# The output projection of the recurrent mixer: four token blocks instead of two taken between the last head's levels

## The diff under test

- The early units now are all four blocks of slabs 0 to 2, 24 units in place of 12. Two are issued at each even step from 0 to 18, and four at steps 26 to 29, behind the matmul that sums the squares of the last head's output. Before, one was issued at each even step from 2 to 18, two at step 20 and one at step 21.
- The first half's sums lie in banks 6, 7, 2, 3 and the second half's in 0, 1, 4, 5. Blocks 2 and 3 go first. Products 8 and 9 of the last head go to banks 0 and 1 in place of 2 and 3, and wait for the picks of levels that used these banks.
- Slab 3 is also split ahead: its high part at the start of the last head on ScalarE, its low part on VectorE behind level 6. `tok_pe` skips slabs 0 to 2 of the first half, and the splits that follow run four slabs ahead in place of three.

```diff
-                self.ahead = 3 if early else 2
+                self.ahead = (4 if len(early) == SB else 3) if early else 2
...
-            tok_products(pe, o, 0, k, t, b)
+            mm = tok_products(pe, o, 0, k, t, b)
+            if t == 1 and len(o.early) == SB and b == o.early[-1]:
+                mm.then_inc(w_used, 1)
...
                     if half == 0 and k == last:
                         ready(pe, True)
+                    if half == 0 and k < last and len(o.early) == SB:
+                        continue
...
-            if 2 <= l < 8:
+            if 2 <= l < 8 or tail and l >= 8:
                 pe.wait_ge(g.picked, 8 * j + l - 1)
...
             if n == 0:
+                pe.wait_ge(hg.v_ready, HG)
+                pe.wait_ge(hg.far_ready, 2 * (HG - 1))
+                pe.wait_ge(hg.o_ready, HG - 2)
+            if n == 4:
                 pe.wait_ge(hg.vs_ready, HG)
                 pe.wait_ge(hg.G_ready, HG)
-                pe.wait_ge(hg.o_ready, HG - 2)
-            k, rest = divmod(n, 4)
-            b, t = divmod(rest, 2)
+            k, rest = divmod(n, 8)
+            b, t = o_hg.early[rest // 2], rest % 2
             tok_early(pe, o_hg, k, t, b)
...
-                if not proj and c % 2 == 0 and 2 <= c <= 20:
-                    hgrn_out_early(pe, c // 2 - 1)
-                if not proj and c in (20, 21):
-                    hgrn_out_early(pe, c - 10)
+                if not proj and c % 2 == 0 and c <= 18:
+                    hgrn_out_early(pe, c)
+                    hgrn_out_early(pe, c + 1)
+                if not proj and 26 <= c < 30:
+                    hgrn_out_early(pe, c - 6)
...
             if not proj:
                 split_hi(act, ph, HG - 1, 6)
+                split_hi(act, ph, HG - 1, 7)
...
+                if not proj and l == 6:
+                    split_lo(dve, ph, HG - 1, 7)
...
-        o_hg = Tok(PH["hgrn_out"], hg.oh, hg.ol, "layer", "lnmg0", "lnmb0", [6, 7, 0, 1, 2, 3, 4, 5], (0, 1))
+        o_hg = Tok(PH["hgrn_out"], hg.oh, hg.ol, "layer", "lnmg0", "lnmb0", [6, 7, 2, 3, 0, 1, 4, 5], (2, 3, 0, 1),
+                   [6, 7, 2, 3, 0, 1, 4, 5])
```

More of the change, by code:

```diff
@@ L519, in program, with __init__ @@
         class Tok(Out):
-            def __init__(self, ph, mh, ml, norm, g, b, banks, early=()):
+            def __init__(self, ph, mh, ml, norm, g, b, banks, early=(), sums=SUM_BANK):
                 self.ph, self.mh, self.ml = ph, mh, ml
-                self.norm, self.g, self.b, self.banks, self.early = norm, g, b, banks, early
-                self.ahead = 3 if early else 2
+                self.norm, self.g, self.b, self.banks, self.early, self.sums = norm, g, b, banks, early, sums
+                self.ahead = (4 if len(early) == SB else 3) if early else 2
                 self.slabs = len(ph.slots) if ph.iters == 2 else len(ph.slots) // 2
@@ L566, in bank_read @@
             def bank_read(self, bank):
-                return self.added(max(SUM_BANK.index(bank) + 1, SB))
+                return self.added(max(self.sums.index(bank) + 1, SB))
             def second_read(self):
@@ L587, in splits @@
                             self.loop_split(split, eng, half, c, k)
-                for k in range(2 * self.rounds, self.slabs - (self.ahead if half else 0)):
+                for k in range(2 * self.rounds, self.slabs - (min(self.ahead, self.slabs) if half else 0)):
                     split(eng, self.ph, *self.at(half, k + self.ahead))
@@ L610, in tok_products @@
             w = slice(t * S, (t + 1) * S)
-            return products(pe, ps[:, SUM_BANK[4 * half + b], :], o.mh[acts], o.ml[acts], wh[slot][:, w],
+            return products(pe, ps[:, o.sums[4 * half + b], :], o.mh[acts], o.ml[acts], wh[slot][:, w],
                             wl[slot][:, w], k == 0 and t == 0, k == o.slabs - 1 and t == 1)
@@ L626, in turn_residual @@
                     for jj in range(4):
-                        mm = pe.transpose(ps[:, SUM_BANK[4 + b], jj * P:(jj + 1) * P],
+                        mm = pe.transpose(ps[:, o.sums[4 + b], jj * P:(jj + 1) * P],
                                           hT[:, 4 * half + jj, b * P:(b + 1) * P], const("ident"))
@@ L670, in turn @@
                                     tokens(b, j // 4)[:, (j % 4) * P:(j % 4 + 1) * P], const("ident"))
-            held = o.banks.index(SUM_BANK[-1])
+            held = o.banks.index(o.sums[-1])
             for b in range(SB - 1):
@@ L679, in tok_pe @@
                             turn(b, j)
-            pe.wait_ge(*o.bank_read(SUM_BANK[-1]))
+            pe.wait_ge(*o.bank_read(o.sums[-1]))
             for b in range(SB - 1):
@@ L695, in tok_act @@
                         for b in range(2):
-                            act.activation(residual[:, 2 * b + half, :], ps[:, SUM_BANK[4 + b], :],
+                            act.activation(residual[:, 2 * b + half, :], ps[:, o.sums[4 + b], :],
                                            ACT.Copy).then_inc(o.res_read.sem, 1)
@@ L757, in add @@
                 if o.norm == "rms":
-                    dve.tensor_tensor(h, residual[:, 2 * b + half, :], ps[:, SUM_BANK[4 * half + b], :],
+                    dve.tensor_tensor(h, residual[:, 2 * b + half, :], ps[:, o.sums[4 * half + b], :],
                                       ALU.add).then_inc(o.added.sem, 1)
                 else:
-                    dve.scalar_tensor_tensor(out=h, in0=h, scalar=ALPHA, in1=ps[:, SUM_BANK[4 * half + b], :],
+                    dve.scalar_tensor_tensor(out=h, in0=h, scalar=ALPHA, in1=ps[:, o.sums[4 * half + b], :],
                                              op0=ALU.mult, op1=ALU.add).then_inc(o.added.sem, 1)
@@ L772, in tok_dve @@
                         for b in range(2, SB):
-                            dve.tensor_scalar(residual[:, 2 * b + half, :], ps[:, SUM_BANK[4 + b], :], 1.0, None,
+                            dve.tensor_scalar(residual[:, 2 * b + half, :], ps[:, o.sums[4 + b], :], 1.0, None,
                                               ALU.mult).then_inc(o.res_read.sem, 1)
@@ L1761, in token_block, with pe_product @@
             return slice(b * P, (b + 1) * P)
-        def pe_product(pe, g, j, l):
+        def pe_product(pe, g, j, l, tail):
             p = l % 2
@@ L1783, in pe_product @@
                 for b in range(2):
-                    mm = pe.matmul(ps[:, 2, token_block(b)], g.KG[:, token_block(2 * b)],
+                    mm = pe.matmul(ps[:, 0 if tail else 2, token_block(b)], g.KG[:, token_block(2 * b)],
                                    g.QF[:, token_block(2 * b + 1)], start=True, stop=True)
@@ L1787, in pe_product @@
                 for b in range(2):
-                    mm = pe.matmul(ps[:, 3, 2 * b * P:2 * (b + 1) * P], g.KG[:, token_block(b)], g.QF[:, 2 * P:S],
+                    mm = pe.matmul(ps[:, 1 if tail else 3, 2 * b * P:2 * (b + 1) * P], g.KG[:, token_block(b)], g.QF[:, 2 * P:S],
                                    start=True, stop=True)
@@ L1821, in at_step @@
                 if attn and c % 2 == 1 and c < 20:
-                    pe_product(pe, g, j, c // 2)
-                if not proj and c % 2 == 0 and 2 <= c <= 20:
-                    hgrn_out_early(pe, c // 2 - 1)
-                if not proj and c in (20, 21):
-                    hgrn_out_early(pe, c - 10)
+                    pe_product(pe, g, j, c // 2, not proj)
+                if not proj and c % 2 == 0 and c <= 18:
[3 more added lines that the diff above has]
+                    hgrn_out_early(pe, c - 6)
                 if attn and c == 22:
@@ L1873, in act_head @@
                 split_hi(act, ph, HG - 1, 6)
+                split_hi(act, ph, HG - 1, 7)
             if attn:
                 act.wait_ge(g.prod_done, 10 * j + 9)
-                act.activation(g.far[:, 0:2 * P], ps[:, 2, 0:2 * P], ACT.Copy).then_inc(g.far_ready, 1)
+                act.activation(g.far[:, 0:2 * P], ps[:, 2 if proj else 0, 0:2 * P], ACT.Copy).then_inc(g.far_ready, 1)
                 act.wait_ge(g.prod_done, 10 * j + 10)
-                act.activation(g.far[:, 2 * P:], ps[:, 3, :], ACT.Copy).then_inc(g.far_ready, 1)
+                act.activation(g.far[:, 2 * P:], ps[:, 3 if proj else 1, :], ACT.Copy).then_inc(g.far_ready, 1)
                 act.wait_ge(g.pv_done, j + 1)
```

## The program it belongs to

```python
def step(state, inp):                       # per head; chunk by chunk
    q_, k_, v_, b_ = inp
    o_inter = jnp.einsum('bhtk,bhkv->bhtv', q_ * jnp.exp(b_), state)
    ...
    o = o_inter + jnp.einsum('bhts,bhsv->bhtv', scores, v_)
    ...
o = o * lax.rsqrt(jnp.mean(jnp.square(o), -1, keepdims=True) + RMS_EPS)
o = o * g_norm_w * jax.nn.silu(heads(g))
mix = o.reshape(B, S, D) @ w_out
h = layer_norm(ALPHA * h + mix, ln_mix_g, ln_mix_b)
```

## Baseline

| | before |
|---|---|
| median of three runs | 2570.66 us |
| profiled execution: its time, its span | 2568.67 us, 2566.9 us |
| TensorE matmul busy | 2483.7 us (97%) |
| VectorE busy | 1438.2 us (56%) |
| ScalarE busy | 917.5 us (36%) |
| chain that ended last, by engine | PE 89%, DVE 6%, ACT 4%, issue 1% |
| chain, recurrent products of levels 1 to 7 | 2% of the span |
| mean granted TensorE clock | 0.991 of full speed |

### Its profile

The page is one execution under the profiler, slowest core; times in us unless marked ns, Lnnn a source line. Parts: engine busy times, 40 slices in busy tenths (PEclk is TensorE's granted clock), DMA queues, the critical chain, the costliest instruction groups (busy, mean ns, idle before and its releaser), DMA issues.

```text
span 2566.9 us, 31485 instructions
## 1 busy us (share of the span) xinstructions
PE 2483.7 (97%) x11738; PEld 2030.4 (79%) x11738; DVE 1438.2 (56%) x2298; ACT 917.5 (36%) x1318; POOL 180.5 (7%) x190
## 2 busy tenths in 40 slices
PE   7999999999899999999999998999999999999997
PEld 5777888888677788888878886788888887788886
DVE  6765655523767465552266665666642654666634
ACT  5443422212655442222233332433322564533312
POOL 0000000000000000000020000000030462000031
PEclk9999999999999999999999999999999999999999
DMA  4121332223121233322321111233223312223232
GB/s 142 50 66 61 95 97 93 89 98 99 50 66 58 66 99 98 98 89 84 98 87 61 65 65 61 89 97 98 90 90 99 132 43 82 90 92 97 82 115 83
DMA packets 60792, 218.95 MB, mean 85 GB/s; under 512 B 6773, under 2 KB 7061, under 8 KB 60576
## 3 DMA queue, kind: packets, MB, share of 16 engines
q1 hardware_dynamic: 58608, 208.74, 25.3%
q0 software_dynamic: 2064, 8.97, 1.0%
q10 hardware_dynamic: 32, 0.02, 0.0%
HBM read 215.59 MB, written 2.12 MB: 85 GB/s over the span
## 4 chain that ended last, share of the span: by engine, by line
PE 89%; DVE 6%; ACT 4%; issue 1%; POOL 0%; DMA 0%; DVEq 0%; ACTq 0%
PE ps L254 27%; PE ps L256 26%; PE ps L255 26%; PE ps L1779 2%; PE ps L1004 2%; PE ps L979 1%; ACT dilated_swap L1099 1%; PE ps L990 1%; PE ps L1373 1%; DVE wl L248 1%; DVE rstd L484 1%; ACT wh L240 0%; PE ps L1362 0%; PE ps L1803 0%; ACT window_p L1460 0%
## 5 line engine op out<-in xcount | busy, mean ns | idle before, releaser
L254 PE MATMUL ps<-xh,wh 128*128 128x512 f32 x2000 | 800.7, 400 | 24.6 <-DVE xl L460 8.9
L256 PE MATMUL ps<-xh,wl 128*128 128x512 f32 x2000 | 783.7, 392 | 0.0
L255 PE MATMUL ps<-xl,wh 128*128 128x512 f32 x2000 | 782.9, 391 | 0.0
L248 DVE TENSOR_TENSOR wl<-raw,wh 128x1024 fp32r<-128x1024 f32 x332 | 410.0, 1236 | 221.1 <-ACT wh L240 220.8
L240 ACT ACTIVATE wh<-raw 128x1024 fp32r<-128x1024 f32 x332 | 349.3, 1054 | 516.3 <-PE ps L256 499.9
L254 PEld LDWEIGHTS ps<-xh,wh 128*128 128x128 f32 x2000 | 378.7, 189 | 107.8 <-issue 11.2
L256 PEld LDWEIGHTS ps<-xh,wl 128*128 128x128 f32 x2000 | 378.0, 189 | 80.5
L255 PEld LDWEIGHTS ps<-xl,wh 128*128 128x128 f32 x2000 | 379.0, 189 | 77.3 <-issue 2.4
L254 PE MATMUL ps<-wh,up_ah 128*128 128x512 f32 x528 | 209.5, 397 | 0.0
L256 PE MATMUL ps<-wh,up_al 128*128 128x512 f32 x528 | 209.3, 396 | 0.0
L255 PE MATMUL ps<-wl,up_ah 128*128 128x512 f32 x528 | 209.3, 396 | 0.0
(11 more groups left out here) (273 smaller groups left out, 3243.9 us busy)
## 6 DMA issues: line engine op xcount, KB each, us to landing
raw<-weights SPq DMA_DIRECT2D x388, 512.0 KB, 3.5
cst<-rows_d POOLq DMA_DIRECT2D x9, 512.0 KB, 4.8
hT<-x_t SPq DMA_DIRECT2D x8, 256.0 KB, 6.8
hgrn_mask<-levels POOLq DMA_DIRECT2D x1, 2048.0 KB, 8.0
window_bias<-bias_rows POOLq DMA_DIRECT2D x1, 2048.0 KB, 10.2
out_t<-hT SPq DMA_DIRECT2D x8, 256.0 KB, 2.2
cst<-consts SPq DMA_DIRECT2D x1, 832.0 KB, 9.3
cvt<-conv SPq DMA_DIRECT2D x1, 176.0 KB, 9.3
```

The lines of the kernel that those rows point to most:

```text
L248: dve.tensor_tensor(wl[slot][:, :], raw[slot][:, :], wh[slot][:, :].bitcast(F32), ALU.subtract).then_inc(lo_done, 1)
L254: pe.matmul(out, w_hi, m_hi, start=first, stop=False, **kw)
L255: pe.matmul(out, w_hi, m_lo, start=False, stop=False, **kw)
L256: return pe.matmul(out, w_lo, m_hi, start=False, stop=last, **kw)
```

## Expected

TensorE, idle within the last head, was taken to alone bound the 20 units left behind it. Gains of 8.4 - 0.2 + 0.7 = 8.9 us gave 2561.8 us, between 2558.8 and 2565.0.

## Timing with the edit

Run time stayed within half a per cent, down by 0.41%.

| | before | after |
|---|---|---|
| median of seven runs | 2569.30 us (2567.87 to 2571.86) | 2559.34 us (2557.62 to 2564.23) |
| ratio to before, 95% interval | | 0.9959, 0.9949 to 0.9968 |
| profiled execution: its time, its span | 2568.67, 2566.9 us | 2559.26, 2557.5 us |
| TensorE matmul busy | 2483.7 us | 2479.9 us |

What follows compares the result with a forecast made beforehand.

Steps and rivals of the forecast that it cites:

- the growth of the levels: Last head's levels: a second 0.70 us unit in 0.56 us idle lengthens each of about seven by 0.14 us, 1.0 us together.
- the clock behind that output: Behind the last head's output: idle time cut to about 3.5 us may end the 1.3 us clock loss; 0.7 us counted gained.
- The main cause: Output projection: twelve units moved forward, 0.70 us each, take 8.4 us out of the part behind the last head's output.
- a later output: End of the last head: its output is ready some 0.2 us later than before.
- The head's start: Start of the last head: the first six units that come forward fit into TensorE's idle time there.
- the three units in front of the value matmuls: Between last product and value matmuls: their removal gives back about 1.0 us.
- The other side: VectorE's adds and layer norm last by 6 us, levels 4.9 us longer: about 2572.7 us; slower by over 0.2%: chance 0.03.

## Afterwards

### Why the prediction was near in its time and wrong in its sum

**The outcome.** The forecast was 2561.8 us, faster by 8.9 us, in a range from 2558.8 to 2565.0; the kernel took 2559.34 us and is faster by 10.5 us (interval 8 to 13). The total came out near the forecast by luck. Two terms were mis-sized: the growth of the levels, by which the head's output came 0.95 us later where 0.2 us were forecast, and the clock behind that output, which was forecast as a gain of 0.7 us and turned out a loss of about 1.2 us. Against these misses stood 3.0 us that were not in the sum at all, from stages that the change does not touch.

**The main cause** is the one named: twelve more units of the output projection run while TensorE used to wait in the last head. With everything of the change kept but only twelve units ahead, as before, the stage behind started 5.7 us later than in the changed kernel (1638.93 against 1633.20 us) and the kernel took 2566.64 us; the rest of the change is worth 0.7 us there. A unit takes 0.70 us, so 8.4 us leave the part behind the head's output; 6.4 us of the changed stage remain as gain, since 0.95 us goes to a later output and about 1.2 us to the clock.

**The head's start: right.** Six units were to fit into its idle time. They did: the product of level 2 starts at 1568.62 us before and at 1568.59 after.

**The levels: the mis-sized term.** The step was: a second unit takes 0.70 us where 0.56 us are idle, so a level grows by 0.14 us, 1.0 us in seven. A level grew by 0.31 us (1.98 to 2.29 us) and the last product came 2.12 us later. The 0.56 us were the idle time of the weight loads, and loads run ahead of the matmuls that they belong to (in the kernel before one starts at 1571.57 us and its matmul at 1571.81). The matmuls of that stretch had been busy for 12.33 of 13.50 us, so they idled for 0.17 us in each of seven levels. The room was between the two: 0.70 us of unit in 0.31 us of growth leave 0.39 us. Taking away the three units in front of the value matmuls gave back 1.2 us, near the 1.0 us forecast. The output was ready 0.95 us later, not 0.2.

**The clock behind the output: the wrong sign.** The step was: a shorter idle time may do away with the fall of the clock, worth 0.7 us. TensorE's granted clock fell to half, 1.2 of 2.4 GHz, all the same, and 5.47 us of work ran at that level where 3.0 us did, a further 1.2 us lost. The low stretch was as long as before, 6.8 to 6.9 us (1591.8 to 1598.6 before, 1595.1 to 1602.0 after), but it began later and so lay more in work and less in idle time. With the idle time filled by matmuls without use the clock stayed at 1.00 and the eight units took 5.7 in place of 8.1 us, so the fall came from the idle time. With the last four units moved behind the output and 6.25 us idle the low stretch again lasted 6.8 us in the trace, and only 3.97 us of it carried work; that kernel's median was still 5.8 us above the changed one's, and its one trace does not show why. The Trainium skill's page "TensorE: Matmul & The Clock Gate", section "HAM oscillation — how this bites in real kernels", reckons the loss as the time spent at the low level times one less the ratio of the two rates, that is half of it. Applied to the whole low stretch of 6.9 us that is an estimate of 3.4 us by that page's rule, and to the 5.47 us of work in it one of 2.7 us; the traces show 2.4 us (8.1 less 5.7), and the measurement stands.

**What the sum did not have.** Two later up-projection stages start behind a layer norm that leaves TensorE idle for 0.69 and 1.49 us, before and after alike. In the kernel before both idle times are followed by 3.4 us at half rate, in the changed kernel by none, in both traces taken of it. That is 1.4 and 1.6 us, 3.0 of the 9.4 us between the two traces. What the change does to the work is not enough to keep the clock up there, and it is not needed for it: the changed kernel with 2.8 us of matmuls without use ahead of the first of these stages starts both at half rate in its trace and takes 2566.17 us, and the kernel before with 1.2 us of them starts both at full clock in its trace and takes 2568.91 us against 2570.61, a difference whose interval holds zero. The idle times ahead of the first of these stages, 0.69 and 1.49 us, are as long in all four traces, and what differs is when they come, so their time is the likely cause. It is argued, not shown: there is one trace of each delayed kernel, both were also late for reasons ahead of the delay (1.75 and 2.69 us), and their executions scatter by 8 and 5 us. What decides at which times a fall comes stays open.

**The other side.** The way to a slower kernel, additions and layer norm on VectorE that come last because the split of slab 7 now stands ahead of them, did not happen: VectorE began them at 1612.78 us, 0.79 us earlier than before, and for the last block it waited 0.37 us for TensorE, 0.38 before.

### What to carry to other kernels

The idle time of the weight loads overstates the room for more work between dependent steps, as they run ahead of the matmuls: here it showed 0.56 us a level, and 0.39 us could be used. A shorter idle time is not always a cheaper one where the clock falls, as 3.49 us with 5.47 us of work at half rate against 6.24 us with 3.0 us show here: count how much of the low stretch lies in work. A change of a few microseconds in one stage moves every later idle time, and 3.0 us, 0.12% of this program, came there; before a gain of that size is put down to an edit, compare the starts of the untouched stages and try the kernel with a plain delay.

### What was not expected of the hardware

- An idle time of 1.49 us, with one of 0.69 us some 2.6 us ahead of its end, and with only transposes in the last 6 us, is followed by 3.4 us at half rate in some traces and by none in others, at the same length. No run tested whether the transposes have a part in it.
- With 1.2 us of added matmuls the rest of the program was 1.9 us shorter in the trace (2.69 us behind the kernel before at the output projection, 0.8 at the end).
- The low stretch behind the head's output lasted 6.8 us with 3.49 us idle and with 6.25 us idle alike; only in the trace of the changed kernel with a delay it began 0.7 us after the work behind 3.49 us idle and ended after some 3.4 us.
